# VectorE's sum of the first state placed between the first two masks of an RWKV block

## What was changed

In a block that has a block before it (`m` > 0), VectorE's first sum of a state is issued after the mask of `pN` and ahead of the mask of `pT`, instead of after both. The mark `NT0`, which TensorE's solve waits for, stays behind the mask of `pT`. Instructions, sizes, buffers and TensorE's own order are the same.

```diff
             mask("pN", Nb[0], "nSL")
+            if m:
+                dve_r_state(dve, l, m - 1, 0)
             mask("pT", Tb[0], "nSU")
             dve.name("NT0", l, m)
-            if m:
-                dve_r_state(dve, l, m - 1, 0)
             dve.wait_ge(pe_done, at("full", "bn", l, m))
```

## The program it belongs to

```python
def rwkv7_scan(r, log_w, k, v, kk, a, S0):
    def step(S, xs):
        rt, wt, kt, vt, kkt, at = xs
        S = (S * jnp.exp(wt)[:, :, None, :]
             - jnp.einsum('bhvk,bhk->bhv', S, kkt)[..., None] * (kkt * at)[:, :, None, :]
             + vt[..., None] * kt[:, :, None, :])
        return S, jnp.einsum('bhvk,bhk->bhv', S, rt)
```

## The kernel as it stood

| what | value |
|---|---|
| time, median of 3 runs (lowest to highest) | 1369.35 us (1355.62 to 1380.11) |
| time of the profiled execution, and its span | 1358.85 us, 1357.2 us |
| mean granted TensorE clock | 0.984 |
| busy: PE, PEld, DVE, ACT | 96%, 69%, 59%, 30% of the span |
| chain that ended last: PE, DVE, issue | 88%, 7%, 3% |
| first matmuls of the solve (L1444) of block 1, layer 0 | start at 284.06 us |
| `wv` copy (L1864) of that block | VectorE idle for 2.26 us before it, released by L1455 |
| time of TensorE in which it waited for a state's sum | 6.1 us, 8 times |

### Its profile

The page is one execution under the profiler, slowest core; times in us unless marked ns, Lnnn a source line. Parts: engine busy times, 40 slices in busy tenths (PEclk is TensorE's granted clock), DMA queues, the critical chain, the costliest instruction groups (busy, mean ns, idle before and its releaser), DMA issues.

```text
span 1357.2 us, 27950 instructions
## 1 busy us (share of the span) xinstructions
PE 1301.7 (96%) x9786; PEld 930.5 (69%) x9786; DVE 804.4 (59%) x2048; ACT 405.4 (30%) x795; POOL 168.8 (12%) x311
## 2 busy tenths in 40 slices
PE   6999999999999999899999999999999999998999
PEld 3686787899874576465457677878898646765644
DVE  1178657777646846773122868587766567477621
ACT  5132102222222155652143211032223221656500
POOL 0000010000000064720000000000000002645200
PEclk9999999999999999899999999999989999999999
DMA  8224432410114055976044244214101232657811
GB/s 360 82 62 127 171 113 63 135 56 32 64 33 204 19 163 150 289 251 261 32 170 142 64 123 166 93 51 135 64 2 64 99 137 63 188 186 188 337 70 55
DMA packets 94368, 171.73 MB, mean 127 GB/s; under 512 B 14241, under 2 KB 80082, under 8 KB 88466
## 3 DMA queue, kind: packets, MB, share of 16 engines
q1 hardware_dynamic: 81362, 123.01, 27.4%
q0 software_dynamic: 12864, 46.92, 10.1%
HBM read 157.08 MB, written 21.12 MB: 131 GB/s over the span
## 4 chain that ended last, share of the span: by engine, by line
PE 88%; DVE 7%; issue 3%; DMA 2%; ACT 0%; SPq 0%; POOL 0%; DVEq 0%; POOLq 0%; ACTq 0%
PE bank L595 18%; PE bank L632 17%; PE bank L2973 8%; PE bank L1296 6%; PE bank L1467 3%; PE bank L1449 2%; PE bank L528 2%; PE bank L1312 2%; PE bank L1444 2%; PE bank L1354 2%; PE bank L857 1%; PE bank L598 1%; PE bank L2452 1%; DVE area L1836 1%; PE bank L2476 1%
## 5 line engine op out<-in xcount | busy, mean ns | idle before, releaser
L595 PE MATMUL bank<-stream,hT 128*128 128x512 f32 (+3 forms) x768 | 260.7, 495 | 1.6 <-DVE hT L462 1.6
L632 PE MATMUL bank<-hT,stream 128*128 128x272 f32 x960 | 227.3, 395 | 0.3 <-DVE area L1709 0.3
L595 PEld LDWEIGHTS bank<-stream,hT 128*128 128x128 f32 x768 | 144.3, 191 | 103.2 <-issue 88.9
L632 PEld LDWEIGHTS bank<-hT,stream 128*128 128x128 f32 x960 | 180.0, 190 | 39.1 <-issue 1.9
L2973 PE MATMUL bank<-stream,YT 128*128 128x512 f32 x256 | 111.3, 594 | 0.0
L1296 PE MATMUL bank<-stream,prm 128*128 128x256 f32 x384 | 89.0, 392 | 3.0 <-DVE area L1120 3.0
L417 POOL DMA_DIRECT2D stream<-in_slcK x128 | 69.4, 552 | 165.7 <-PE bank L598 135.5
L2973 PEld LDWEIGHTS bank<-stream,YT 128*128 128x128 f32 x256 | 48.2, 190 | 59.1 <-issue 59.1
L1296 PEld LDWEIGHTS bank<-stream,prm 128*128 128x128 f32 x384 | 74.5, 196 | 15.9 <-issue 5.4
L417 POOL DMA_DIRECT2D stream<-in_slcV x128 | 68.9, 542 | 67.0 <-PE bank L2436 33.1
L2992 DVE TENSOR_TENSOR X<-bank,X 128x512 f32<-128x512 f32 x16 | 11.1, 692 | 83.0 <-PE bank L2973 82.9
(11 more groups left out here) (636 smaller groups left out, 2208.2 us busy)
## 6 DMA issues: line engine op xcount, KB each, us to landing
stream<-in_cmpL SPq DMA_DIRECT2D x256, 128.0 KB, 2.3
stream<-in_win_ SPq DMA_DIRECT2D x12, 2048.0 KB, 8.2
stream<-in_slcK SPq DMA_DIRECT2D x128, 64.0 KB, 2.3
stream<-in_slcK POOLq DMA_DIRECT2D x128, 64.0 KB, 2.5
stream<-in_slcV SPq DMA_DIRECT2D x128, 64.0 KB, 4.0
stream<-in_slcV POOLq DMA_DIRECT2D x128, 64.0 KB, 4.6
stream<-in_wout SPq DMA_DIRECT2D x4, 2048.0 KB, 11.4
out_winpast<-in_winraw POOLq DMA_DIRECT2D x2, 4064.0 KB, 25.9
```

The costliest lines, as they stand in the source:

```text
L595: last = nc.tensor.matmul(ps[:, 0:w], hT[:, k, tok(i)], ws[:, k, :], start=(k == 0), stop=(k == KT - 1))
L632: last = nc.tensor.matmul(ps[:, 0:HALF], ws[:, k, 128 * f:128 * f + 128], hT[:, k, HALF * s:HALF * s + HALF], start=(k == 0), stop=(k == K ...
```

## Timing with the edit

New time over old: 0.9919, so faster.

The changed kernel took 1352.20 us (median of 19 runs) beside 1364.65 us for the kernel before (19 runs): a ratio of 0.9919 with a 95% interval of 0.9898 to 0.9940. That is 0.81% of 1364.65, or 11 us, three times the 3.6 us of the forecast's sum; the median of 1352.20 us lies 0.2 us inside the range.

The account below looks back on a forecast made before the run. TensorE was taken to bound the stretch; about 0.6 us saved in each of six blocks summed to 3.6 us (0.3%). The forecast was 1364 us, range 1352 to 1376, with no starting time stated for the subtraction.

Parts of the forecast that it names:

- the forecast's sum: Six blocks, each about 0.6 us shorter: 3.6 us or 0.3% of the whole, at most 6 x 0.72 = 4.3 us.
- TensorE bounds the stretch and its stop is the cost: TensorE, busy 96% of the span, visibly stops once a block: 0.90 us before the second state step, awaiting VectorE's first sum.
- the second step would start 0.72 us earlier, with a stop near 0.2 us: In a block, the second state step starts near 280.43 instead of 281.15; TensorE's stop falls from 0.90 to about 0.2 us.
- The idle time of VectorE ahead of its second sum: VectorE's 0.42 us wait before its second sum, 2.5 us in six places, was to vanish.
- about 0.1 us would be given back at the third step: VectorE's second sum ends near 281.6, TensorE would be ready near 281.5; about 0.6 us a block is left.
- the second mask's delay costs nothing: The second mask ends 0.3 us later, near 281.1, but the solve needing it begins only at 284.06.
- The rival built on that delay: The 0.3 us delay reaches every block's solve, earlier states win nothing: 1.8 us more, 1371 us; no separate chance given.

Follow-up runs that it names:

- the repeat: The changed kernel unaltered, run again on one chip against the kernel before: ratio 0.9914 (0.9874 to 0.9953), median of twelve runs 1359.95 us against 1363.66 us.

## Review

### Why the prediction was right in its direction and too small in its sum

**The main cause.** The change removes most of TensorE's stop of 0.90 us ahead of the second state step, and with it the half clock that followed the stop. With VectorE's new order kept and TensorE's wait alone put back, the whole gain was gone (1362.73 us beside 1363.07 us). In block 1 of layer 0 the kernel before lost 1.98 us (10.29 us from its first products to the read-out of the state, against 8.31 us for a block of the changed kernel at full clock). A block with the wait put back, in which the clock did not fall, took 8.76 us, so only 0.45 us of the 1.98 us was waiting. The other 1.53 us came from TensorE's clock, which went from 2.4 to 1.2 GHz (granted 1.00, then 0.51 over 3.40 us) 1.65 us after the second step had started, and was still there in the dense matmuls of the solve: eight of their instructions took 2.07 us, and 1.16 us in the changed kernel. Counted over all six traces, among the woven blocks whose clock had not already fallen near the start of the products, it fell behind the second step in 8 of 9 with the stop, and in none of 14 with the stop shortened or filled with work.

**How far that explains the 11 us.** Over six blocks 0.45 us is 2.7 us of waiting, and a fall of 1.53 us in each would be 9.2 us of clock, together 11.9 us; the measured gain is 11 us, with an interval of 8 to 14. The agreement must not be read as proof, as it takes the changed kernel to have no falls. In its two traced executions 4 of 12 blocks had one near the start of the products, three of these over the whole block, and the six blocks together took 59.90 and 64.58 us against 66.56 us before: 6.7 and 2.0 us less. (These two executions took 1361.52 and 1366.55 us, more than the median.) Nor is the mean granted clock of whole executions clearly higher. In the repeat, on one chip, it averaged 0.975 over twelve executions of the changed kernel and 0.976 over 23 of the kernel before, yet the average time was 1360.5 us against 1365.6 us. Straight lines of time against mean clock through these runs give, as an estimate, 6.6 us less for the changed kernel at an equal clock of 0.976 (5 to 8), more than the 2.7 us of waiting. So the larger part of the gain doesn't show as a higher mean clock of the whole execution. The one short fall in the changed kernel cost 1.03 us (9.87 against 8.84 us) and not 1.53 us, so a fall may cost less where it now stands, but that is a single block. How the gain of whole executions divides between waiting and clock is not shown.

**That TensorE bounds the stretch and its stop is the cost: right, and shown.** With the wait alone put back the ratio was 0.9992 (0.9961 to 1.0023), against 0.9919 (0.9898 to 0.9940) for the change. The earlier sum is worth nothing except through that stop.

**That the second step would start 0.72 us earlier, with a stop near 0.2 us: right.** In the changed kernel it started 2.81 us behind the start of the products (945.90 to 948.71 us), against 3.53 us in the kernel before (277.62 to 281.15 us) and with the wait put back, which is the 0.72 us, with a stop of 0.17 us. The idle time of VectorE ahead of its second sum, 0.42 us in each of the six blocks before, vanished where the clock stayed up, as forecast.

**That about 0.1 us would be given back at the third step, leaving 0.6 us a block: too high.** This was a slip in the working. The forecast had the second step start at 280.43 us and the second sum end at 281.6 us, and a step starts 0.06 us after its sum; that puts the third step 1.23 us behind the second, 0.22 us more than the 1.01 us of before (281.15 to 282.16 us). So its own times left 0.5 us a block, or 3.0 us. Measured, the distance grew to 1.24 us, with a stop of 0.16 us, and 0.45 us were left.

**That the second mask's delay costs nothing: right.** In block 1 of layer 0 of the changed kernel it ended at 281.19 us, and the solve that needs it began at 283.19 us. The rival built on that delay, 1371 us, did not come about.

**That the sum is 6 x 0.6 = 3.6 us, at most 4.3: the step that failed.** It priced the stop as idle time alone, and had no term for the clock, which in block 1 of layer 0 was the larger one (1.53 us against 0.45 us). The term could have been suspected from the trace of the kernel before: the stop was followed by matmuls of one kind that took 0.71 us and then 0.97 us (L1354), and the mean granted clock of each of the six windows was 0.84 or less. The predicted 1364 us was 12 us too long. Some 9 us of that is the sum; the other 3 us is its base, since 1364 + 3.6 = 1367.6 us and 19 runs of the kernel before have a median of 1364.65 us. That the range, from 1352 us, held the 1352.20 us is luck: it was made wide for the scatter of the runs.

**What bears on the clock.** Two more kernels had TensorE work on constants in the place of the stop, with the second step about as late as before (3.54 and 3.43 us behind the start of the products, against 3.53 us). Neither had a fall behind the second step, in 12 blocks; three blocks of each had one near the start of the products instead. In time, the one in the old order gained 0.24% (0.9949 to 1.0004), the one in the new order 0.69% (0.9902 to 0.9959). So work in the gap brings part of the gain with hardly any waiting saved, surely so only in the new order, and how much stays loose. The split into 0.45 and 1.53 us rests on single blocks of the traces.

The Trainium skill's page "TensorE: Matmul & The Clock Gate", section "A second HAM failure mode: psum-queue depth-cycling", tells of another kernel, in which short idle times between groups of matmuls make the clock swing between its two levels, with a cost that is paid between bursts. The trace of the kernel before agrees on the swing: a stop of about 0.90 us in five of the six blocks, and behind each of these five a fall. The cost lay here in the matmuls themselves, which took longer.

### What to carry to other kernels

Price a short stop of TensorE by the durations of the rows behind it, not only by its idle time: if the same kind of matmul takes longer after the stop than ahead of it, look at the granted clock in windows around it, and add that to the sum. Here shortening a 0.90 us stop to 0.17 us saved 0.45 us of waiting a block, and 1.53 us of slow matmuls where the clock had fallen behind it. Where an order can't be changed, work that TensorE has anyway might be moved into the stop; the runs tried this with useless work alone, and the clock then fell near the start of the products in 6 of 12 blocks.

### What the runs showed that was not expected

A stop shorter than a microsecond was enough to be followed by a half-clock stretch, yet not always: with the wait put back, one block had the 0.90 us stop at a clock of 1.00 throughout and took 9.19 us, while the three with a fall behind it took 10.9 us. Filling the stop did not abolish falls but left those near the start of the products, behind a part made of 32x64 matmuls. The changed kernel shows stretches in which the whole block runs at half clock (14.42 us at 0.53, against 8.84 us at 1.00), one block in one traced execution and two in the other, and more of this length in its decode parts (1037 to 1051 us in the first, 366 to 381 and 1042 to 1057 us in the other). The trace of the kernel before has none so long; that of the filled kernel in the new order has one (1033 to 1047 us). In the repeat, three of twelve executions of the changed kernel took 1371.51 to 1378.59 us at mean granted clocks of 0.959 to 0.964; such stretches would account for that, but none of the three was traced. What makes them so long, and whether the change brings them on, is not shown.
